# Gate products of routed experts in two rounded parts, with exact one-hots kept in the buffers of the V rows

### What is the reference?

```python
def peer(h, w_query, sub_keys, expert_u, expert_v):
    ...
    s = jnp.einsum('thpd,pkd->thpk', q, sub_keys).astype(jnp.float32)
    s_top, i_top = lax.top_k(s, K)                       # K = 16 of 128 keys, for each half
    cand = (s_top[:, :, 0, :, None] + s_top[:, :, 1, None, :]).reshape(T, PEER_HEADS, K * K)
    cand_idx = (i_top[:, :, 0, :, None] * PEER_N_KEYS + i_top[:, :, 1, None, :]).reshape(T, PEER_HEADS, K * K)
    best, pos = lax.top_k(cand, K)
    eidx = jnp.take_along_axis(cand_idx, pos, axis=-1)
    g = jax.nn.softmax(best, axis=-1)
    ...
        u = expert_u[ib]
        a = jax.nn.gelu(jnp.einsum('thkd,td->thk', u, xb).astype(jnp.float32), approximate=False)
        w = (gb * a).astype(expert_v.dtype)
        return jnp.einsum('thk,thkd->td', w, expert_v[ib])
```

### Which lines change?

The one-hots are written as rounded values into `expert_v_hi` and `expert_v_lo`. Each share is split into a high part (a rounded copy by ScalarE) and a low part (a subtraction by VectorE), once for a tile. GpSimd multiplies one one-hot by the high part in place; ahead of that ScalarE writes the same one-hot times the low part into `expert_w_hi` or `expert_w_lo`, one activation for each token. TensorE makes two products for a token, on rounded operands, which add up in PSUM.

```diff
--- before.py
+++ after.py
@@ -1965,10 +1965,14 @@
         flat_s = s[:, :, :, :].rearrange("p i g k -> p i (g k)")
         v_raw = [flat_s[:, 1 - j, :].rearrange("p (o n) -> p o n", o=2) for j in range(2)]
         row_ring = [flat_s[:, 2 + r // 2, (r % 2) * D:(r % 2 + 1) * D] for r in range(4)] + [more_hots[:, r, :] for r in range(2)]
-        hots = [flat_s[:, 0, 0:1024], flat_s[:, 0, 1024:2048], more_hots[:, 0, :], more_hots[:, 1, :]]
-        hots = [x.rearrange("p (o t k) -> p o t k", o=2, t=BATCH) for x in hots]
         w_hi, w_lo = (sb(f"expert_w_{part}", [P, 2, TD], F32R) for part in ("hi", "lo"))
         v_hi, v_lo = (sb(f"expert_v_{part}", [P, 2, D], F32R) for part in ("hi", "lo"))
+        marks = [x.rearrange("p (o t k) -> p o t k", o=2, t=BATCH)
+                 for x in (v_hi[:, 0, :], v_hi[:, 1, :], v_lo[:, 0, :], v_lo[:, 1, :])]
+        hots = [x.bitcast(F32) for x in marks]
+        marks_lo = [w[:, :, :].rearrange("p j t -> p (j t)")[:, 0:BATCH * NKEY].rearrange("p (t k) -> p t k", t=BATCH)
+                    for w in (w_hi, w_lo)]
+        share_hi, share_lo = (w[:, :, :].rearrange("p j t -> p (j t)")[:, BATCH * NKEY:BATCH * NKEY + P] for w in (w_hi, w_lo))
         stage = [x[:, 0:NB * CHUNK].rearrange("p (k t) -> p k t", t=CHUNK)
                  for x in (rows4, b.x[:, :, :].rearrange("p a n -> p (a n)"))]
         top = sb("peer_top", [P, G, PK])
@@ -2018,6 +2022,9 @@
         list_up = b.sem("peer_list_turned")
         list_out = b.sem("peer_list_out")
         first_hot = b.sem("peer_first_hot")
+        first_lo = b.sem("peer_first_hot_lo")
+        share_hi_done = b.sem("peer_share_hi")
+        share_lo_done = b.sem("peer_share_lo")
         second_hot = b.sem("peer_second_hot")
         gate_up = b.sem("peer_gate_up")
         gate_out = b.sem("peer_gate_out")
@@ -2148,8 +2155,9 @@
 
                     i, t0 = n // PER_TILE, n % PER_TILE * BATCH
                     pool.wait_ge(second_hot, n + 1)
-                    share = lists_t[:, i, 2, t0:t0 + BATCH].unsqueeze(2).to_broadcast([P, BATCH, NKEY])
-                    nc.gpsimd.tensor_tensor(hots[n % HOTS][:, 0, :, :], hots[n % HOTS][:, 0, :, :], share,
+                    pool.wait_ge(first_lo, n + 1)
+                    share = share_hi.bitcast(F32)[:, t0:t0 + BATCH].unsqueeze(2).to_broadcast([P, BATCH, NKEY])
+                    nc.gpsimd.tensor_tensor(marks[n % HOTS][:, 0, :, :], hots[n % HOTS][:, 0, :, :], share,
                                             ALU.mult).then_inc(first_hot, 1)
 
                 for n in range(ROUNDED, G + FIRST):
@@ -2271,12 +2279,14 @@
 
                     i, t0 = n // PER_TILE, n % PER_TILE * BATCH
                     if n % PER_TILE == 0:
-                        dve.wait_ge(list_out, i + 1)
+                        dve.wait_ge(share_hi_done, i + 1)
+                        nc.vector.tensor_tensor(share_lo[:, :], lists_t[:, i, 2, :], share_hi[:, :],
+                                                ALU.subtract).then_inc(share_lo_done, 1)
                     if n >= HOTS:
                         dve.wait_ge(gate_up, n - HOTS + 1)
                     every = keys_ps.unsqueeze(1).unsqueeze(1).to_broadcast([P, 2, BATCH, NKEY])
                     cols = lists_t[:, i, 0:2, t0:t0 + BATCH].unsqueeze(3).to_broadcast([P, 2, BATCH, NKEY])
-                    nc.vector.tensor_tensor(hots[n % HOTS], cols, every, ALU.is_equal).then_inc(second_hot, 1)
+                    nc.vector.tensor_tensor(marks[n % HOTS], cols, every, ALU.is_equal).then_inc(second_hot, 1)
 
                 def weigh(m):
                     q = m // QUAD
@@ -2432,6 +2442,20 @@
                     act.wait_ge(list_up, i + 1)
                     nc.scalar.activation(lists_t[:, i, :, :].rearrange("p a t -> p (a t)"), b.ps[:, 4, 0:3 * P],
                                          ACT.Copy).then_inc(list_out, 1)
+                    act.wait_ge(list_out, i + 1)
+                    nc.scalar.activation(share_hi[:, :], lists_t[:, i, 2, :], ACT.Copy).then_inc(share_hi_done, 1)
+
+                def low_marks(n):
+                    i, t0 = n // PER_TILE, n % PER_TILE * BATCH
+                    if n % PER_TILE == 0:
+                        act.wait_ge(share_lo_done, i + 1)
+                    act.wait_ge(second_hot, n + 1)
+                    if n >= 2:
+                        act.wait_ge(gate_up, n - 1)
+                    for t in range(BATCH):
+                        ins = nc.scalar.activation(marks_lo[n % 2][:, t, :], hots[n % HOTS][:, 0, t, :], ACT.Copy,
+                                                   scale=share_lo.bitcast(F32)[:, t0 + t:t0 + t + 1])
+                    ins.then_inc(first_lo, 1)
 
                 def exps(i):
                     act.wait_ge(routed, whole_at[i])
@@ -2479,8 +2503,12 @@
                 for i in range(ND):
                     if i:
                         list_cols(i)
+                    low_marks(i * PER_TILE)
+                    low_marks(i * PER_TILE + 1)
                     for n in range(i * PER_TILE, (i + 1) * PER_TILE):
                         gate_cols(n)
+                        if n + 2 < (i + 1) * PER_TILE:
+                            low_marks(n + 2)
                         if (n + 1) % EVERY[i] == 0:
                             gelu(done)
                             u_round(G + done + 2)
@@ -2591,8 +2619,9 @@
                     pe.wait_ge(first_hot, n + 1)
                     pe.wait_ge(second_hot, n + 1)
                     for t in range(BATCH):
-                        ins = mm(nc, b.ps[:, gate_banks[n % 4], t * NKEY:(t + 1) * NKEY], hots[n % HOTS][:, 1, t, :],
-                                 hots[n % HOTS][:, 0, t, :], True, True)
+                        gate = b.ps[:, gate_banks[n % 4], t * NKEY:(t + 1) * NKEY]
+                        mm(nc, gate, marks[n % HOTS][:, 1, t, :], marks[n % HOTS][:, 0, t, :], True, False)
+                        ins = mm(nc, gate, marks[n % HOTS][:, 1, t, :], marks_lo[n % 2][:, t, :], False, True)
                     ins.then_inc(gate_up, 1)
 
                 for g in range(G):
```

### What does the profiler show before the change?

One profiled execution on the slowest core, in us unless ns is written; L12 is line 12 of the kernel. 1 busy time (PEld: TensorE's weight loads), 2 busy tenths in 40 slices (PEclk: granted clock), 3 DMA queues, 4 the chain that ended last, 5 costly groups with the idle time before them and its releaser, 6 DMA issues. The chain is left out here.

```text
span 3133.4 us, 37728 instructions
## 1 busy us (share of the span) xinstructions
PE 2874.8 (92%) x14118; PEld 2430.1 (78%) x14118; DVE 2039.4 (65%) x3527; ACT 1075.7 (34%) x1574; POOL 821.0 (26%) x534
## 2 busy tenths in 40 slices
PE   4999997987879799998998789999999999999998
PEld 4788885875567678886865669998989999898776
DVE  6773756547742343334646349989689989898887
ACT  1321214233342332123324243555633333333333
POOL 0000000000001000000000134666677777776220
PEclk9999997989789999998998889999999999999999
DMA  7774732200023233331300123566798899888995
GB/s 275 247 249 148 247 114 70 89 26 21 9 56 94 80 94 94 94 95 66 103 3 17 54 84 134 170 194 189 228 356 322 320 337 328 303 336 312 352 348 194
DMA packets 298412, 536.70 MB, mean 171 GB/s; under 512 B 12584, under 2 KB 193164, under 8 KB 280460
## 3 DMA queue, kind: packets, MB, share of 16 engines
q1 hardware_dynamic: 211696, 375.07, 35.1%
q0 software_dynamic: 36864, 134.23, 11.8%
q10 hardware_dynamic: 49692, 25.28, 2.9%
HBM read 495.73 MB, written 38.80 MB: 171 GB/s over the span
## 5 line engine op out<-in xcount | busy, mean ns | idle before, releaser
L173 PE MATMUL ps<-query_h_hi,expert_u_hi 128*128 128x384 f32 (+1 forms) x1152 | 399.6, 347 | 3.8 <-ACT expert_u_hi L2396 2.8
L173 PE MATMUL ps<-query_h_lo,expert_u_hi 128*128 128x384 f32 (+1 forms) x1152 | 395.5, 343 | 0.0
L2135 POOL TENSOR_TENSOR expert_u_lo<-feat,expert_u_hi 128x1024 fp32r<-128x1024 f32 x142 | 348.9, 2458 | 131.0 <-ACT expert_u_hi L2396 129.6
L173 PE MATMUL ps<-expert_v_hi,expert_w_hi 128*128 128x512 f32 x768 | 302.8, 394 | 8.6 <-DVE expert_w_lo L2303 6.0
L173 PE MATMUL ps<-expert_v_hi,expert_w_lo 128*128 128x512 f32 x768 | 301.1, 392 | 0.0
L173 PE MATMUL ps<-expert_v_lo,expert_w_hi 128*128 128x512 f32 x768 | 301.0, 392 | 0.0
L173 PE MATMUL ps<-ffn_h_hi,ffn_w_hi 128*128 128x512 f32 x704 | 279.1, 396 | 7.2 <-DVE ffn_h_lo L636 5.5
L2308 DVE TENSOR_TENSOR expert_v_lo<-peer_s,expert_v_hi 128x1024 fp32r<-128x1024 f32 x128 | 204.1, 1595 | 120.8 <-ACT expert_v_hi L2404 118.8
L173 PE MATMUL ps<-ffn_h_hi,ffn_w_lo 128*128 128x512 f32 x704 | 276.8, 393 | 0.0
L173 PE MATMUL ps<-ffn_h_lo,ffn_w_hi 128*128 128x512 f32 x704 | 276.4, 393 | 0.0
L221 DVE TENSOR_TENSOR ffn_w_lo<-ffn_w_raw,ffn_w_hi 128x2048 fp32r<-128x2048 f32 x66 | 151.1, 2289 | 150.9 <-ACT ffn_w_hi L217 150.9
(11 more groups left out here) (452 smaller groups left out, 6301.3 us busy)
## 6 DMA issues: line engine op xcount, KB each, us to landing
feat<-in_expert_u_blocks SPq DMA_DIRECT2D x64, 1024.0 KB
peer_s<-in_expert_v_blocks SPq DMA_DIRECT2D x64, 1024.0 KB
gate_rows<-expert_gates SPq DMA_DIRECT2D x31, 768.0 KB
ffn_w_raw<-in_w_gate SPq DMA_DIRECT2D x44, 512.0 KB, 4.0
ffn_w_raw<-in_w_up SPq DMA_DIRECT2D x44, 512.0 KB, 5.2
ffn_w_raw<-in_w_down SPq DMA_DIRECT2D x22, 1024.0 KB, 4.9
gate_rows<-in_w_mod SPq DMA_DIRECT2D x18, 1024.0 KB, 6.4
in_w_raw<-in_w_in SPq DMA_DIRECT2D x16, 1024.0 KB, 5.1
```

Of the source, the lines that this page charges most:

```text
L173: return nc.tensor.matmul(out, lhsT, rhs, start=start, stop=stop, skip_group_check=True)
L2135: nc.gpsimd.tensor_tensor(u_lo[:, n % 2, :, :], u_raw[:, n // 2 % 2, n % 2, :, :], u_hi[:, n % 2, :, :], ALU.subtract).then_inc(u_lo_done, 1)
```

### How long did it take before?

| | |
|---|---|
| median of three runs | 3152.37 us (3136.53 to 3157.01) |
| profiled execution, its own time | 3135.32 us, span 3133.4 us |
| PE busy | 2874.8 us (92%) |
| PE weight loads | 2430.1 us (78%) |
| DVE busy | 2039.4 us (65%) |
| ACT busy | 1075.7 us (34%) |
| POOL busy | 821.0 us (26%) |
| mean granted TensorE clock | 0.955 |

### What did the forecast say?

VectorE and TensorE together were taken to set the gate-product stretch's pace, with ScalarE becoming a third full engine. Losses of 6 to 10, 10 to 14 and 7 us made about 27 over 3152: 3178 us, range 3147 to 3212.

### Faster or slower?

The edit cost 2.8% of the run time.

The changed kernel takes 3231.93 us (median of 4 runs, 3226.26 to 3247.04) against 3150.18 us before: a ratio of 1.0275, 95% interval 1.0245 to 1.0305, some 86 us slower. (The two medians lie 82 us apart.

What follows compares the result with a forecast made beforehand.

Steps and rivals of the forecast that it cites:

- 6.0 us of work for two batches fit in 6.4 us: First two token tiles: ScalarE needs about 6.0 us for two batches, where a pair now takes 6.4.
- tiles one and two should lose 6 to 10 us: First two token tiles of the gate-product stretch: they lose little, 6 to 10 us.
- tile three 10 to 14: Last tile, 74 us: ScalarE gets 38 us more and the tile ends at 84 or later, losing 10 to 14 us.
- the tile starts 7: Three tile starts gain a round trip over ScalarE, VectorE and ScalarE of 2 to 3 us each: 7 us.
- each multiply of GpSimd waits for a low part: Gate-product stretch: GpSimd's multiplies stay but each waits for ScalarE's low part, whose input it overwrites; no size given.
- ScalarE's order ties the low parts to evictions and roundings: Gate-product stretch: ScalarE, a third full engine, ties evictions, low parts and next expert block's roundings together; no size given.
- no gain on TensorE from the rounded format: Gate products: two rounded products cost about the same as two records of 288 ns; at best a few us gained.
- The new activation: ScalarE, gate-product stretch: 384 activations with a column scale, about 0.3 us each after overlap, 115 us in all.
- the stages behind give nothing back: Stages after the gate products: bound by TensorE and VectorE, they give back none of the loss.
- The way to 3140 us: Gate-product stretch: cheaper rounded products and activations pipelined at 0.2 us shrink it some 12 us; no separate chance given.

### Why was the prediction wrong?

**Main cause.** The change puts a step of ScalarE between VectorE's compares and TensorE's products, and it can run only two batches ahead. In the third tile TensorE takes four batches behind each block of dots with U, and it waits at the third for ScalarE to go through GELU, rounding, eviction and the low part. With the low parts left out (both products made from the high part) the kernel took 3141.3 us, ratio 1.0008. With ScalarE doing the same 384 activations and nobody waiting for them it took 3171.58 us, ratio 1.0106, against 1.0275 with the change. So of 86 us the dependence costs 53 and the work alone 33. Making the low parts four batches ahead, at the same work and with a fifth buffer of one-hots, brought 3193.6 us, ratio 1.0153: 38 of the 53 us came back with the depth. By the intervals of these ratios each of the shares of the dependence is uncertain by some 15 us; the length of the stage gives the same picture in the traces (63.3 us for the dependence, 43.4 of them back).

**The forecast of the time.** 3178 us with a range of 3147 to 3212 was forecast; 3231.93 us was measured. The direction was right, but the size was off by a factor of three: 27 us over the kernel before against 86. (3152 and about 27 add up to 3179, not 3178; that changes nothing.)

**The step that failed.** The prediction added ScalarE's busy times and compared them with the time of a tile: 6.0 us of work for two batches fit in 6.4 us, so tiles one and two should lose 6 to 10 us, tile three 10 to 14, and the tile starts 7. It said that each multiply of GpSimd waits for a low part and that ScalarE's order ties the low parts to evictions and roundings, but gave the waits that follow no term. Measured were 43.4 us for tiles one and two with their starts and 45.5 us for tile three. Capacity wasn't the limit: ScalarE is busy 265 of 371 us, and with the same work and no dependence tile three took 76.3 us, against 113.7 with the change and 68.2 before. The sum should have followed the chain from the end of the dots to the third batch: GELU 0.49, rounding 1.05, eviction 1.03, low part 1.24 and GpSimd 1.04 us, in the trace of the changed kernel 4.9 us from 2240.0 to 2244.89, overlaps and short gaps included, against the 1.8 us in which TensorE works off the two batches that are ready. That leaves 3.0 us idle for a group. Taking one link out of this chain was not enough. With GpSimd multiplying at once the third tile was 7.6 us shorter in the trace and the time stayed (3223.36 us, ratio 1.0267); with GELU and rounding one batch later TensorE waited for two batches of a group instead of one, 4.6 us in all, and the time stayed too (3228.17 us, ratio 1.0269). In tiles one and two a group has only two batches, so this chain alone does not explain their loss; of their 43.4 us the runs put 25.9 on the dependence and 17.5 on ScalarE's work.

**The clock was left out.** The prediction had no term for TensorE's clock. In a group of tile three the idle time is 3.0 us, but the group takes 14.01 us instead of 7.74, 6.3 more. Most of the other 3.3 us is TensorE at 1.2 instead of 2.4 GHz after each wait: two batches take 3.69 us, against 1.78 at full clock, and the first products of the dots are slow as well. Over the stage TensorE's busy time rises by 41.4 us at an equal number of records, nearly as much as its idle time (47.5 us). The Trainium skill, TensorE: Matmul & The Clock Gate, section "HAM oscillation — how this bites in real kernels", describes such a kernel, where a wait before every block of matmuls makes each block start cold. By this page the wait is paid again in slower matmuls, and the trace agrees: a granted clock of 0.73 in tile three.

**What ScalarE's work costs by itself.** By the trace the 33 us come from a place that the prediction named in half a sentence (its order ties evictions, low parts and roundings together) and gave no price. In the kernel that does this work while nobody waits for its result, GpSimd waited 49.2 us for rounded U blocks instead of 23.9, and TensorE 12.9 instead of 2.8. This is read from the trace; no run took the late rounding away alone.

**What was right.** The prediction counted no gain on TensorE from the rounded format: two products of a token start 0.11 us apart, and so did the two records of the plain f32 product, and with the low parts left out the ratio was 1.0008. Its 7 us for the tile starts are of the right order: TensorE waited there 15.9 us for GpSimd's first multiply, against 11.2 us for VectorE's one-hots before. The new activation was put at 0.40 us and 0.3 us after overlap, 115 us in all; it shows 386 to 396 ns, four take 1.23 us, and ScalarE's busy time rose by 102 us. The Trainium skill, ScalarE: Activation LUTs, section "What ACT_TABLE_LOAD costs", gives about 280 ns plus 0.833 ns for each element for an activation with a column operand as bias; worked out for 128 elements that is an estimate of 387 ns. The trace agrees with its 387 ns for a column operand as scale. It was right, too, that the stages behind give nothing back: 890.2 against 887.4 us. The way to 3140 us, by cheaper products and small activations at 0.2 us each, didn't come up: the products start as far apart as the f32 records, and four activations take 1.23 us.

**What stays open.** How the remaining 15 us of the dependence (ratio 1.0153 four batches ahead against 1.0106 with nobody waiting, a difference no larger than its uncertainty) come about wasn't isolated. Whether the fifth buffer of one-hots alone would have given part of the 38 us wasn't tried. The waits in tiles one and two were not followed one by one: TensorE's idle time there has 9.9 us at the tile starts, 12.5 us behind evictions and 12.2 us for which the profile names no releaser. The share of the clock is read from the traces; no run held the clock up while leaving the waits in.

### What carries over to other kernels?

Before a step is put between two engines that work in step, count how many batches ahead it can run and how many its consumer takes in one go; busy time that fits is not enough. Follow one period from the event that blocks the in-order engine to the first use of what it makes next. Where the consumer is TensorE, look at the granted clock behind each wait: here a wait of 3.0 us in every 14 us cost about as much again in matmuls at half clock.

### What did the runs show of the hardware?

Products on rounded operands (fp32r) with 128 weights and 128 columns started 0.11 us apart at full clock, from 2240.06 to 2241.63 us in the kernel after, and 0.21 us apart at half clock, behind the wait that ended at 2244.89. In the kernel before, products of the same format with 200 columns started just as far apart:

```profile
603.87 0.28 PE L173 MATMUL ps<-in_w_lo,in_h_hi 128*128 128x200 f32 x1
603.98 0.28 PE L173 MATMUL ps<-in_w_hi,in_h_lo 128*128 128x200 f32 x1
604.09 0.27 PE L173 MATMUL ps<-in_w_hi,in_h_hi 128*128 128x200 f32 x1
```

So 128 columns instead of 200 bought nothing here, where every product has weights of its own. The two records of a plain f32 product of 128 columns also start 0.11 us apart (8 tokens in 1.78 us, 2223.61 to 2225.39 in the kernel before), so splitting it into two rounded ones left TensorE's time as it was. GpSimd's multiply took 1040 ns with a rounded output and 1040 ns with a plain one, and VectorE's compare 1218 against 1217 ns.
